# The rests of nine weight chunks: GpSimd's subtractions moved to VectorE, between head norms

## The diff under test

GpSimd's nine subtractions go. VectorE makes rest 0 at the start of the norm, before the reciprocal; rest i/2+1 behind the scaling of item i, for even i (rests 1 to 7); and rest 8 behind the last rotation. There are 13 items. The order on the other engines stays as it was.

```diff
-        def pool_rest(g, S, n):
+        def vec_rest(v, S, i):
             at = plan[S["name"]]
-            for i in range(n):
-                if i == 1:
-                    g.wait_ge(h_made, at["h"])
-                g.wait_ge(hi_made, at["split"] + i + 1)
-                if i >= 2:
-                    g.wait_ge(split_used, at["split"] + i)
-                slot = (at["chunk"] + i) % WEIGHT_SLOTS
-                g.eng.tensor_tensor(S["lo"][i % 2][:, :], ring[:, slot, :], S["hi"][:, i % 2, :].bitcast(F32),
-                                    ALU.subtract).then_inc(used[slot], 1)
+            v.wait_ge(hi_made, at["split"] + i + 1)
+            if i >= 2:
+                v.wait_ge(split_used, at["split"] + i)
+            slot = (at["chunk"] + i) % WEIGHT_SLOTS
+            v.eng.tensor_tensor(S["lo"][i % 2][:, :], ring[:, slot, :], S["hi"][:, i % 2, :].bitcast(F32),
+                                ALU.subtract).then_inc(used[slot], 1)
...
 # vec_norm
             if split in (FFN, FFN_SIDE):
                 v.seen[hi_made] = v.job["split"]
                 vec_lo(v, split["ahead"], 0)
+            elif split:
+                vec_rest(v, split, 0)
             j = v.take("V")
             v.wait_ge(freed["V"][j % 4], v.frees(j))
             v.eng.reciprocal(rsum[:, 0:n], rsum[:, 0:n]).then_inc(v_self, 1)
...
 # vec_heads
             for i in range(len(items) + 1):
                 if i < len(items):
                     scale(i)
+                if split and i % 2 == 0:
+                    vec_rest(v, split, i // 2 + 1)
                 if i and items[i - 1]["rot"]:
                     rotate(i - 1)
+                if split and i == len(items):
+                    vec_rest(v, split, 8)
...
-            vec_heads(v, rope_items0(), two(rt0), in0, ro0)
+            vec_heads(v, rope_items0(), two(rt0), in0, ro0, SPLIT0)
...
 # gpsimd
-            g.wait_ge(side_read, 1)
-            pool_rest(g, SPLIT0, 9)
```

More of the change, by code:

```diff
@@ L237, in build @@
         x_made, h_made = sem("x_tiles_made"), sem("h_tile_made")
-        side_read = sem("side_modulation_read")
         head_summed = sem("index_head_summed")
@@ L778, in act_heads_step, with vec_heads @@
                 act_root(act, norm[i - 1], rt[(i - 1) % 2][:, 0:it["n"]], it["over"], par("eps"))
-        def vec_heads(v, items, rt, inv_t, rot_t):
+        def vec_heads(v, items, rt, inv_t, rot_t, split=None):
             v.stage()
@@ L2135, in _ @@
             vec_mods(v, 0, side_mods, MOD_FIRST, N_MOD)
-            eng.sem_inc(side_read, 1)
             vec_norm(v, TC, 4, split=SPLIT0)
```

## The computation

```python
def mix_window_diff(h, hc, w_in, w_out, a_q_norm, a_k_norm, ...):
    aq, bq, ak, av, bk, bv = split_cols(h @ w_in, AB_SPLITS)
    ak_c, av_c, bk_c, bv_c = split_cols(hc @ w_in[:, AB_Q_WIDTH:], AB_SPLITS[2:])
    aq = apply_rope2d(rms_norm(aq.reshape(B, S, A_HEADS, HEAD_DIM), a_q_norm), *rope)
    ak = apply_rope2d(rms_norm(ak.reshape(B, S, A_KV_HEADS, HEAD_DIM), a_k_norm), *rope)
    ...
    bq = diff_qk(bq, b_q_norm, rope)
    bk = diff_qk(bk, b_k_norm, rope)
    ...
```

## The kernel as it stood

| what | value |
|---|---|
| median of 3 runs | 3630.92 us (3627.92 to 3634.61) |
| the profiled execution | 3630.09 us, span 3628.3 us |
| busy over the span: TensorE / VectorE / ScalarE / GpSimd | 92% / 45% / 34% / 2% |
| the first mixer's projections, 529 to 654 us: nine rests on GpSimd in all | 9 x 4.62 us |
| the same subtraction on VectorE, in the feed-forward stages (L400) | 264 x 2.29 us |
| the norm ahead: reciprocal starts, GpSimd's first rest starts | 495.19 us, 497.10 us |
| the norm's first multiply, beside that rest; the fourth, without one | 3.70 us; 0.68 us |
| head sum and rotation matmul starts in the middle of the loop | 574.66 us, 575.52 us |

### One profiled run, no edit

The page is one execution under the profiler, slowest core; times in us unless marked ns, Lnnn a source line. Parts: engine busy times, 40 slices in busy tenths (PEclk is TensorE's granted clock), DMA queues, the critical chain, the costliest instruction groups (busy, mean ns, idle before and its releaser), DMA issues.

```text
span 3628.3 us, 50776 instructions
## 1 busy us (share of the span) xinstructions
PE 3330.2 (92%) x20584; PEld 2721.0 (75%) x20584; DVE 1642.3 (45%) x2229; ACT 1232.4 (34%) x1822; POOL 61.5 (2%) x25
## 2 busy tenths in 40 slices
PE   5999989998999899999998999999679999996898
PEld 2787757554888678885635998987569999874798
DVE  2232348663333433333534555524745555247354
ACT  3222233553222332223223444422234444132343
POOL 0000012000000000000000000000000000000000
PEclk8999989999999999999968999999799999997999
DMA  6433411562222222222202444533025444320343
GB/s 272 174 128 139 174 59 59 198 232 81 93 93 96 79 93 93 96 90 96 90 0 94 174 175 152 184 117 105 2 90 178 174 162 175 119 79 1 116 175 115
DMA packets 60536, 437.19 MB, mean 120 GB/s; under 512 B 6608, under 2 KB 7888, under 8 KB 8016
## 3 DMA queue, kind: packets, MB, share of 16 engines
q1 hardware_dynamic: 59216, 424.70, 32.2%
q10 hardware_dynamic: 864, 5.80, 0.4%
q0 software_dynamic: 288, 4.29, 0.3%
HBM read 433.72 MB, written 1.05 MB: 120 GB/s over the span
## 4 chain that ended last, share of the span: by engine, by line
PE 84%; DVE 9%; ACT 4%; issue 2%; DMA 1%; DVEq 0%; ACTq 0%; SPq 0%
PE bankA L522 27%; PE bankV L522 27%; PE bankA L455 13%; PE bankV L455 4%; PE bankV L878 3%; PE bankA L369 2%; PE bankA L901 2%; DVE arena L789 2%; PE bankA L890 1%; ACT arena L317 1%; DVE arena L417 1%; DMA ring<-in_stream 1%; PE bankV L1558 1%; DVE arena L793 1%; ACT h_hi L324 1%
## 5 line engine op out<-in xcount | busy, mean ns | idle before, releaser
L400 DVE TENSOR_TENSOR w_lo<-ring,w_hi 128x2048 fp32r<-128x2048 f32 x264 | 605.2, 2292 | 882.1 <-ACT w_hi L394 876.1
L394 ACT ACTIVATE w_hi<-ring 128x2048 fp32r<-128x2048 f32 x264 | 503.8, 1908 | 502.4 <-PE bankA L522 416.0
L522 PE MATMUL bankA<-h_hi,w_lo 128*128 128x256 f32 (+2 forms) x1408 | 472.2, 335 | 55.9 <-DVE h_lo L434 54.0
L522 PE MATMUL bankA<-h_lo,w_hi 128*128 128x256 f32 (+2 forms) x1408 | 462.5, 329 | 0.0
L522 PE MATMUL bankA<-h_hi,w_hi 128*128 128x256 f32 (+2 forms) x1408 | 462.2, 328 | 0.0
L522 PE MATMUL bankV<-h_hi,w_lo 128*128 128x256 f32 (+2 forms) x1408 | 456.2, 324 | 1.6 <-DVE w_lo L400 1.6
L522 PE MATMUL bankV<-h_hi,w_hi 128*128 128x256 f32 (+2 forms) x1408 | 454.3, 323 | 0.0
L522 PE MATMUL bankV<-h_lo,w_hi 128*128 128x256 f32 (+2 forms) x1408 | 454.3, 323 | 0.0
L455 PE MATMUL bankA<-hT,ring 128*128 128x256 f32 (+2 forms) x1296 | 340.3, 425 | 27.2 <-DVEq L2020 13.9
L522 PEld LDWEIGHTS bankA<-h_hi,w_lo 128*128 128x128 f32 (+1 forms) x1408 | 272.6, 194 | 101.1 <-issue 55.4
L455 PEld LDWEIGHTS bankA<-hT,ring 128*128 128x128 f32 (+1 forms) x1296 | 254.5, 198 | 110.3 <-issue 55.0
(11 more groups left out here) (259 smaller groups left out, 4650.7 us busy)
## 6 DMA issues: line engine op xcount, KB each, us to landing
ring<-in_stream SPq DMA_DIRECT2D x404, 1024.0 KB, 4.8
shared<-in_tab POOLq DMA_DIRECT2D x1, 2144.0 KB, 11.3
xT<-in_xT ACTq DMA_DIRECT2D x1, 2048.0 KB, 21.4
arena<-in_bias POOLq DMA_DIRECT2D x1, 2048.0 KB, 8.6
pk<-in_pack ACTq DMA_DIRECT2D x1, 1617.0 KB, 8.1
shared<-in_tab ACTq DMA_DIRECT2D x1, 1280.0 KB, 23.8
out<-hT SPq DMA_DIRECT2D x1, 1024.0 KB, 4.5
const<-in_const ACTq DMA_DIRECT2D x1, 449.0 KB, 11.3
```

The lines of the kernel that those rows point to most:

```text
L394: act.eng.activation(w_hi[:, sp % 2, :], ring[:, c % WEIGHT_SLOTS, :], ACT.Copy).then_inc(hi_made, 1)
L400: v.eng.tensor_tensor(w_lo[:, sp % 2, :], ring[:, c % WEIGHT_SLOTS, :], w_hi[:, sp % 2, :].bitcast(F32), ALU.subtract).then_inc(used[c % W ...
L522: ins = pe.eng.matmul(out, l[wc], r, start=start and q == 0, stop=stop and q == 2)
```

## A guess before measuring

It took a ScalarE, VectorE and TensorE loop, not one engine's load, as the bound. Six loops 14.5 us, end stalls 7.7 and 2.7, norm 1.2: together 26, clock perhaps 2 more; expected 3658 us, range 3648 to 3674.

## Timing with the edit

The kernel now needs 1.2% more time.

The changed kernel takes 3670.16 us (median of 4 runs, 3661.14 to 3671.26) against 3629.42 us before (median of 4, 3619.33 to 3634.61): ratio 1.0122, 95% interval 1.0102 to 1.0141. It is slower by about 41 us. Its profiled execution is the shortest of the four, 3661.14 us, span 3659.0 us.

A forecast was written before the change was run, and what follows sets the result against it.

The forecast's parts named there:

- the loop through ScalarE, VectorE and TensorE: In the projections, per pair of tiles: sets the pace, growing from 15.99 to 18.5 us, about 2.4 us more, six times.
- its pieces, 6.8, 2.0, 0.9 and 8.9 us: One loop: reciprocal to rest 6.8, rest matmuls 2.0, head sum 0.9, then 8.9 us to the next reciprocal.
- The last piece: End of the loop, up to the next reciprocal: 593.08 − 584.20 = 8.9 us.
- The size of the stalls without the clock: TensorE waiting for late rests: 14.5 us over six loops, 7.7 us at chunk 7, about 2.7 us at chunk 8.
- The granted clock: Behind the long stall: a lower granted clock may add 2 us more.
- The rest ahead of the norm's reciprocal: In the norm: holds the reciprocal 4.2 us, the faster multiply gives 3 back, costing 1.2 us.
- VectorE's multiply becoming faster without GpSimd: Head's scaling in the loop: from 3.42 us while GpSimd runs to 0.75 us, shorter by 2.7 us.
- the subtraction is worth about half as much time on VectorE: In the loop on VectorE: each rest made there adds 2.29 us.
- The strongest rival: In the loop: VectorE's load alone sets it, rests come in time, 3628 us; faster 3%, within 0.2% 4%.

## Looking back

### Why the prediction held, and where one term was mis-sized

The main cause of the measured outcome: the rest of a weight chunk (its low-order part, which the last eight of an output's 24 matmuls need) moved behind the scaling of a head that is ready only after TensorE has begun the tile which needs that rest. So TensorE stands still in the middle of every even tile but the first, six times, and once in each of the last two chunks, and behind part of those stalls its clock falls. In the changed kernel its matmuls wait 33.3 us for rests, eight times. The stage from the first head's reciprocal to the first attention matmul grows from 125.3 to 162.0 us, 36.7 us. Undoing only the place, with all rests still on VectorE but one pair of tiles earlier, gave 3622.2 us beside 3626.6 us for the kernel before and 3670.2 us for the changed one.

- That the loop through ScalarE, VectorE and TensorE, which turns out a pair of heads, would grow, and not VectorE's load decide: right. The forecast was 18.5 us for a loop of 15.99. The loop is 18.45 us where the clock is whole. The sum behind the forecast was loose: its pieces, 6.8, 2.0, 0.9 and 8.9 us, add up to 18.6, and 18.5 is 2.5 us more than 15.99, not the 2.4 that was taken six times. The last piece, from the matmuls that turn a head to the next reciprocal, measured 8.6 us in place of 8.9, so that the slips cancel; that the total came out to a tenth is in part luck.
- The size of the stalls without the clock: right. The forecast was 14.5 us for six loops, and 7.7 and 2.7 us at the last two chunks, together 24.9. With matmuls added that keep TensorE busy through most of each stall, granted clock 1.00, the stage was 150.68 − 125.31 = 25.4 us longer than before: 14.4 us up to the last head's reciprocal, 11.0 us behind it. The waits at the last two chunks were 7.73 and 2.73 us.
- The granted clock, forecast as perhaps 2 us more behind the one long stall: the term that was mis-sized. The other 162.03 − 150.68 = 11.4 us of the stage is clock, 15.5 us in a second execution of the same kernel. Most of it is in the loops, which the forecast left at full clock. In the first execution the eight rest matmuls took 2.13 us behind two of the six waits in the loops and 2.83 to 3.78 us behind the other four, and the head sum behind them up to 1.7 us in place of 0.86. The first head's reciprocal to the last one's took 126.1 us in the changed kernel and 118.7 us with TensorE kept busy, 7.4 us; behind the last reciprocal another 4.0 us. In the second execution it was 12.3 and 3.2 us. This is most of the 12 us by which the measured time, 3670 us, lies above the expected 3658, inside the range. For the whole kernel the added matmuls gave back 22.6 us between medians, and what of the 7 us beyond the stage is more than scatter stays open.
- The rest ahead of the norm's reciprocal, forecast to cost 1.2 us: about 0.4. From the first update of x ahead of the norm to the first head's reciprocal it is 529.68 − 482.73 = 46.95 us, before 528.98 − 482.46 = 46.52. The last of the activations' rests is indeed 1.1 us later, but the 34 matmuls behind it took 9.82 us in place of 10.45; why is open.
- VectorE's multiply becoming faster without GpSimd: right. Every second head's went from about 3.4 us to 0.75. That brings the rest, which stands behind it, 2.7 us sooner, and at this place it is late all the same. In the kernel before, the multiply at 580.59 ended at 584.01, just behind the GpSimd subtraction that ran from 578.87 to 583.46. The Trainium skill, page "SBUF — State Buffer", section "SBUF: two separate sides", says that the two engines share a port pair as an exclusive lock, and that a VectorE operation with two SBUF inputs can be the one that is held for the whole instruction of the other; the trace agrees, 3.42 us beside a GpSimd subtraction and 0.75 us without one.
- That the subtraction is worth about half as much time on VectorE, 2.29 us against 4.62: right. The Trainium skill, page "GPSIMD Engine Reference", section 3.1, gives 2293 and 4497 ns for a float32 two-tensor addition of this length; the trace agrees within 3%.
- The strongest rival, VectorE's load alone setting the loop at about 3628 us, did not happen, but it is what the earlier place gives: with each rest a pair ahead the chain is all VectorE, a loop takes 15.44 us, and the kernel 3622.2 us, ratio 0.9993 (0.9980 to 1.0006) to the kernel before. And the late place without VectorE's added work, the rests on GpSimd but released where the change makes them, gave 3686.7 us, worse than the change.

### What to carry to other kernels

When work moves from an engine with its own queue into another engine's program, ask first when it is wanted and what stands ahead of it there: nine subtractions of half the length cost 41 us behind the wrong head norm and nothing that could be measured one pair of tiles earlier. Count a stall of the matmul engine twice, once for the wait and once for the clock that it may lose behind it: here 25.4 us, and 11.4 and 15.5 us in two executions. Here the six short stalls of the loop, 3.7 to 4.4 us each, lost 7.4 us to the clock in one execution and 12.3 in the other, more than the two at the end of the stage (4.0 and 3.2 us), one of which was 7.7 us long.

### What was not expected of the hardware

Equal waits did not cost equal clock. In one execution of the changed kernel a wait of 3.70 us was followed by eight matmuls in 2.13 us, and the next wait, 3.73 us, by the same eight in 3.64 us; in another, waits of 3.69 to 3.73 us were followed by 2.59, 3.78, 2.61 and 3.78 us, with loops of 20.1 us behind the lesser of these and 20.8 to 20.9 us behind the greater. What decides it no run shows. The traces put the stage's mean granted clock at 0.91 of full in the one and 0.88 in the other, between the two levels of 2.4 and 1.2 GHz, and the stage's time at 162.0 and 166.2 us. It also paid to give TensorE work whose results are thrown away: with 162 more matmuls in the stalls the stage was 11.4 and 15.5 us shorter than in the two executions, at a granted clock of 1.00.
